# A two-layer decoder step on eight cores: the output norms worked bank by bank, the weight multiplied in before the power, the last output stored from the residual

**Profiler page.** The page is one execution under the profiler, slowest core; times in us unless marked ns, Lnnn a source line. Parts: engine busy times, 40 slices in busy tenths (PEclk is TensorE's granted clock), DMA queues, the critical chain, the costliest instruction groups (busy, mean ns, idle before and its releaser), DMA issues.

```text
span 1703.1 us, 28009 instructions; the slowest of 8 cores (1683.1 to 1703.1 us)
## 1 busy us (share of the span) xinstructions
PE 1629.4 (96%) x10119; PEld 829.1 (49%) x10119; DVE 708.4 (42%) x1215; ACT 620.8 (36%) x1089; POOL 236.0 (14%) x330
## 2 busy tenths in 40 slices
PE   4789999999999999999998999999999999999997
PEld 2345444444456654444443444444445665444443
DVE  3566452112446654121345645333244566511123
ACT  4342351111357673111245335322244677311111
POOL 2120120001122121101112012000112122100000
PEclk9989999999999999999999999999999999999998
DMA  7985163526090085646399364957807307654411
GB/s 160 150 125 81 26 110 52 75 44 94 1 157 6 1 134 96 98 70 118 99 169 187 96 100 68 193 106 158 161 23 102 60 2 113 111 75 72 66 50 51
DMA packets 144186, 155.78 MB, mean 91 GB/s; under 512 B 7394, under 2 KB 137044, under 8 KB 144052
## 3 DMA queue, kind: packets, MB, share of 16 engines
q0 software_dynamic: 116576, 111.47, 44.3%
q1 hardware_dynamic: 27476, 42.53, 8.4%
HBM read 246.89 MB, written 18.55 MB: 156 GB/s over the span
## 4 chain that ended last, share of the span: by engine, by line
PE 83%; DMA 10%; DVE 2%; issue 2%; POOL 1%; ACT 1%; DVEq 0%; POOLq 0%; SPq 0%; ACTq 0%
PE ps L566 81%; DMA t<-sg_w_in 5%; DMA t<-gla_w_in 3%; PE ps L585 2%; DMA yp<-t 1%; DVE t L519 1%; POOL t L542 1%; DVE t L534 1%; DMA t<-xp 1%; ACT t L508 1%; POOL t L593 0%; DVE t L527 0%; DVE t L539 0%; DVEq L1167 0%; ACT L508 0%
## 5 line engine op out<-in xcount | busy, mean ns | idle before, releaser
L566 PE MATMUL ps<-t,t 128*128 128x512 bf16 (+8 forms) x9351 | 1599.4, 334 | 54.1 <-DMA t<-sg_w_in 29.1
L566 PEld LDWEIGHTS ps<-t,t 128*128 128x128 bf16 (+3 forms) x9351 | 784.3, 99 | 832.0 <-issue 76.8
L508 ACT ACTIVATE t<-ps 128x512 bf16<-128x512 f32 (+6 forms) x611 | 358.3, 601 | 793.0 <-PE ps L566 755.7
L519 DVE TENSOR_TENSOR t<-t,ps 128x512 bf16<-128x512 bf16 x188 | 123.1, 657 | 433.0 <-PE ps L566 431.4
L534 DVE SCALAR_TENSOR_TENSOR t<-ps,t,t 128x1024 f32<-128x1024 f32 (+3 forms) x212 | 161.7, 789 | 94.5 <-POOL t L542 51.0
L542 POOL TENSOR_TENSOR t<-t,t 128x1 f32<-128x1 f32 (+2 forms) x170 | 113.6, 670 | 619.9 <-DVE t L527 619.5
L508 ACT ACTIVATE t<-t 128x1024 bf16<-128x1024 f32 (+3 forms) x153 | 119.0, 779 | 202.2 <-DVE t L534 100.9
L519 DVE TENSOR_TENSOR t<-t,t 128x1024 f32<-128x1024 f32 (+7 forms) x208 | 156.3, 770 | 27.9 <-ACT t L508 19.9
L593 POOL DMA_DIRECT2D t<-ffn_w x72 | 63.5, 884 | 643.3 <-PE ps L566 626.7
L519 DVE TENSOR_TENSOR t<-ps,t 128x1024 bf16<-128x1024 bf16 (+2 forms) x84 | 90.2, 1075 | 134.8 <-PE ps L585 101.8
L508 ACT ACTIVATE t<-t,t 128x1024 bf16<-128x1024 f32 (+2 forms) x76 | 94.5, 1245 | 61.4 <-POOL t L542 60.1
(11 more groups left out here) (28 smaller groups left out, 98.1 us busy)
## 6 DMA issues: line engine op xcount, KB each, us to landing
t<-ffn_w POOLq DMA_DIRECT2D x56, 1024.0 KB, 11.2
t<-sg_w_in POOLq DMA_DIRECT2D x16, 1024.0 KB, 24.1
t<-gla_w_in POOLq DMA_DIRECT2D x12, 1024.0 KB, 17.5
t<-xp SPq DMA_DIRECT2D x16, 512.0 KB, 11.6
t<-sg_w_out POOLq DMA_DIRECT2D x8, 1024.0 KB, 14.3
t<-st_in SPq DMA_DIRECT2D x64, 128.0 KB, 3.8
yp<-t SPq DMA_DIRECT2D x16, 512.0 KB, 2.8
sts<-t SPq DMA_DIRECT2D x64, 128.0 KB, 4.6
```

The costliest lines, as they stand in the source:

```text
L508: return e.activation(out=rz(out), in_=rz(in_), func=func, scale=scale, **kw)
L519: return P.op(eng, lambda e: e.tensor_tensor(out=rz(out), in0=rz(a), in1=rz(b), op=op), [a, b], [out], cost, prio=prio)
L566: ins_ = e.matmul(o, rz(l), rz(r), start=a, stop=b)
```

**Timings so far.**

| what | before |
|---|---|
| time, median of 3 runs | 1705.77 us (1704.28 to 1708.86) |
| the profiled execution's own time | 1704.62 us |
| its span on the slowest core | 1703.1 us (other cores from 1683.1 us) |
| TensorE matmuls busy | 1629.4 us, 96% of the span |
| VectorE busy | 708.4 us, 42% |
| ScalarE busy | 620.8 us, 36% |
| GpSimd busy | 236.0 us, 14% |
| granted TensorE clock, this core | 0.99 of full speed |

**Reference program.**

```python
def rms_norm(x, g):
    xf = x.astype(jnp.float32)
    y = xf * lax.rsqrt(jnp.mean(xf * xf, axis=-1, keepdims=True) + EPS)
    return (y * g.astype(jnp.float32)).astype(x.dtype)

for i in range(DEPTH):          # layer 0: spatial gating, layer 1: gated linear attention
    h = rms_norm(x, norm_g[i, 0])
    m = mixer(h)                # of width 1024, by a matmul at its end
    x = x + rms_norm(m, norm_g[i, 1])
    h = rms_norm(x, norm_g[i, 2])
    x = x + rms_norm(swiglu(h, ffn_w13[i], ffn_w2[i]), norm_g[i, 3])
```

**Change tried.**

`norm_out` takes the mean square of a prompt tile in two halves, one for each PSUM bank, and multiplies each half by the weight into `tmp` once the last matmul of the tile is done. After the power one operation multiplies `tmp` by it and adds x. In the last pass the output is written over x and stored from there, the last tile's in two halves. The plan keeps its dependences in PSUM by bank, where before it kept them by buffer of one or two banks. `done` is the operation of the tile's last matmuls.

```diff
+    def parts(self):
+        size = 1024 if self.bf else 512
+        return sum(1 << k for k in range(self.off // size, (self.off + self.n - 1) // size + 1))
...
-            for (u, ue, uw) in b.users:
+            for (u, ue, uw, up) in b.users:
+                if not parts & up:
+                    continue
...
-    def norm_out(T, mb, to=None):
+    def norm_out(T, mb, done, to=None, free=False):
         np_ = T.np_
         c = newstat()
         tr_ = Res("tmp")
         tm = part(tr_, np_, 0, D)
-        src = PV(mb, np_, D)
+        half = lambda k: part(tr_, np_, k * 512, (k + 1) * 512)
         if T is stile:
-            src = tm
             for j in range(4):
                 copy(part(tr_, np_, j * 256, (j + 1) * 256), PV(mb, np_, 256, 0, p0=32 * j))
-        act(small("junk", np_, 0, D), src, AF.Square, scale=1.0 / 32, accum=c(0, np_))
-        ts(c(1, np_), c(0, np_), EPS, None, ALU.add)
-        power(c(2, np_), c(1, np_), np_, 1)
-        stt(tm, src, c(2, np_), gb[0:np_, :], ALU.mult, ALU.mult)
+            act(small("junk", np_, 0, D), tm, AF.Square, scale=1.0 / 32, accum=c(0, np_))
+            ts(c(2, np_), c(0, np_), EPS, None, ALU.add)
+            tt(tm, tm, gb[0:np_, :], ALU.mult)
+        else:
+            jr = Res("junk")
+            for k in range(2):
+                b = PV(mb, np_, 512, k * 512)
+                act(part(jr, np_, k * 512, (k + 1) * 512), b, AF.Square, scale=1.0 / 32, accum=c(k, np_))
+                tt(half(k), b, gb[0:np_, k * 512:(k + 1) * 512], ALU.mult, after=[done])
+            ts(c(2, np_), c(0, np_), c(1, np_), EPS, ALU.add, ALU.add)
+        power(c(3, np_), c(2, np_), np_, 1)
         if to is None:
-            tt(T.x, T.x, tm, ALU.add)
+            stt(T.x, tm, c(3, np_), T.x, ALU.mult, ALU.add)
         else:
-            tt(tm, T.x, tm, ALU.add)
-            store(to, tm, "ys%s" % T.name, np_ * 4096)
+            last = T is tiles[-1] and free
+            for k in range(2 if last else 1):
+                w = slice(k * 512, (k + 1) * 512) if last else slice(0, D)
+                t_ = part(tr_, np_, w.start, w.stop)
+                y_ = T.x[:, w] if free else t_
+                stt(y_, t_, c(3, np_), T.x[:, w], ALU.mult, ALU.add)
+                store(to[:, w], y_, "ys%s%d" % (T.name, k), np_ * 4096)
...
-                norm_out(T, mb, yp[r0:r0 + 128, :])
+                norm_out(T, mb, done, yp[r0:r0 + 128, :], s == NSB - 1)
```

More of the change, by code:

```diff
@@ L57, in __init__, with parts @@
         self.bank, self.n, self.f32, self.make = bank, n, f32, make
+    def parts(self):
+        return 1
 class Plan:
@@ L99, in op @@
             if isinstance(x, (PV, LV)):
-                seen.setdefault(x.bank, False)
+                seen[x.bank] = (seen.get(x.bank, (False, 0))[0], seen.get(x.bank, (False, 0))[1] | x.parts())
             else:
@@ L104, in op @@
             if isinstance(x, (PV, LV)):
-                seen[x.bank] = True
+                seen[x.bank] = (True, seen.get(x.bank, (False, 0))[1] | x.parts())
             else:
@@ L116, in op @@
             deps.add(self.dma_last[dma])
-        for b, wr in seen.items():
+        for b, (wr, parts) in seen.items():
             if not b.users:
@@ L127, in op @@
                 deps.add(u)
-            b.users.append((idx, eng, wr))
+            b.users.append((idx, eng, wr, parts))
         deps.discard(idx)
@@ L159, in schedule @@
         for b in self.res:
-            for (u, _, _) in b.users:
+            for (u, _, _, _) in b.users:
                 b.pre |= mask[u]
         for b in self.res:
-            for (u, _, _) in b.users:
+            for (u, _, _, _) in b.users:
                 for c in ops[u]["banks"]:
@@ L273, in schedule @@
                         if prev is not None:
-                            for (u, ue, uw) in prev.users:
+                            for (u, ue, uw, _) in prev.users:
                                 if not (b.kind == "ps" and ue == PE and o["eng"] == PE):
@@ L515, in vcost, with tt @@
         return 0.16 + n * 0.00052
-    def tt(out, a, b, op, prio=None, eng=DVE):
+    def tt(out, a, b, op, prio=None, eng=DVE, after=()):
         cost = vcost(out, a, b) if eng == DVE else 0.15 + free_of(out) * 0.00215
         return P.op(eng, lambda e: e.tensor_tensor(out=rz(out), in0=rz(a), in1=rz(b), op=op), [a, b], [out], cost,
-                    prio=prio)
+                    prio=prio, after=after)
     def ts(out, a, s1, s2, op0, op1=None, prio=None):
@@ L793, in gating @@
     def gating(s):
+        done = None
         load_gb(0, 1)
@@ L875, in gating @@
                     v = vg[T.name // 4]
-                    mm(PV(mb, 128, 512, nn * 512), [(v[:, kc, colsof(T.name)], W[kc // 8, nn][:, kc % 8, :])
+                    done = mm(PV(mb, 128, 512, nn * 512), [(v[:, kc, colsof(T.name)], W[kc // 8, nn][:, kc % 8, :])
                                                     for kc in range(16)])
@@ L879, in gating @@
                 continue
-            norm_out(T, mb)
+            norm_out(T, mb, done)
             norm_in(T, 1)
     def ffn(s, li, withs):
+        done = None
         for jj in range(6):
@@ L923, in ffn @@
                     g = gTf[T.name // 4]
-                    mm(PV(mb, 128, 512, nn * 512), [(g[:, kc, colsof(T.name)], W[kc // 8, nn][:, kc % 8, :])
+                    done = mm(PV(mb, 128, 512, nn * 512), [(g[:, kc, colsof(T.name)], W[kc // 8, nn][:, kc % 8, :])
                                                     for kc in range(NFF)])
@@ L929, in ffn @@
             if li == 0:
-                norm_out(T, mb)
+                norm_out(T, mb, done)
                 norm_in(T, 2)
             elif T is stile:
-                norm_out(T, mb, ysam[:, :])
+                norm_out(T, mb, done, ysam[:, :], True)
             else:
                 r0 = (s * TPS + T.name) * 128
-                norm_out(T, mb, yp[r0:r0 + 128, :])
+                norm_out(T, mb, done, yp[r0:r0 + 128, :], s == NSB - 1)
                 if s + 1 < NSB:
@@ L963, in out_proj @@
         np_ = T.np_
-        mb = Res("ps", 1 if T is stile else 2)
+        mb, done = Res("ps", 1 if T is stile else 2), None
         if T is stile:
@@ L968, in out_proj @@
             for nn in range(2):
-                mm(PV(mb, np_, 512, nn * 512), [(src[:, kc, 0:np_], W[nn][:, kc, :]) for kc in range(8)])
-        norm_out(T, mb)
+                done = mm(PV(mb, np_, 512, nn * 512), [(src[:, kc, 0:np_], W[nn][:, kc, :]) for kc in range(8)])
+        norm_out(T, mb, done)
         norm_in(T, 3)
```

**After the run.** About level: a run takes 0.42% less time than it did.

The changed kernel takes 0.9958 of the time before (95% interval 0.9949 to 0.9967), which is 7.2 us of about 1707 us. A second comparison gave 0.9952 (0.9935 to 0.9969). The medians of all 20 runs, 1707.76 us before and 1702.37 us after, include executions in which one half of the chip ran at a lower clock; the ratios and every other time in this text leave these out. Without them the median after is 1700.6 us. The forecast was 1699.0 us, from a sum of 6.7 us.

A forecast was written before the change was run, and what follows sets the result against it. TensorE was taken to bound the kernel, its matmuls busy for 96% of the span, so gains come only where the norm ends last. 4.2 us at the end plus 2.5 us inside made 6.7 us: 1699.0 us, range 1693.5 to 1704.

The forecast's parts named there:

- sum of 6.7 us: Whole kernel: 4.2 us less at the end plus 2.5 us inside, giving 1699.0 us.
- the stretch behind the last matmul: End of the kernel: the wait for the work tile's store goes, ending near 1695.2 instead of 1699.3 us, 4.2 us less.
- The prediction's sum for this stretch: After the last matmul: two multiplies of 0.66 us each, sum of squares 0.5, power and hops 0.55 to 0.9, add 1.35 us.
- the half square hides beside the two multiplies: Last tile's norm: the half square runs beside two multiplies of 0.66 us each, adding no time of its own.
- Inside, the count: TensorE's waits, mostly at stage ends: norm chain about 1.5 us shorter, work tile held through the power; 2.5 us counted.
- nothing between the two passes: Between the two passes: stores still come from the work tile, so no gain expected.
- its way to a slower kernel: Attention: work tile's longer hold or blocked multiply delays VectorE, 0.6 us on each of 16 tiles; about 1710 us, slower 0.06.
- the direction: Whole kernel: faster 0.61, within 0.3% 0.33, slower 0.06.

**Why the prediction was right.**

**The end gave 4.2 us, the main part of the gain, and this is shown.** The prediction took 4.2 us off the stretch behind the last matmul. It was 12.0 us on every core before and 7.8 us on every core after. The larger piece is the wait for the single work tile, which held a tile's output until its store had landed: with only the store moved to the residual, the norm left as it was, the stretch was 8.8 us, 3.2 us less; with only the norm changed it stayed at 12.1 us, because the last tile's multiply still waited 2.90 us for the previous tile's store. Behind that wait a shorter norm buys nothing at the end. Once it is gone, the new norm gives the other 1.0 us, of which working bank by bank is 0.9 us: the whole change with the norm in one piece had 8.7 us.

The prediction's sum for this stretch was right term by term to a few tenths. Its two half multiplies took 1.7 us from the last matmul instead of 1.3 us, since the second starts only when the half square is read out; the sum of squares, the power and their hops took 0.9 us instead of 1.05 to 1.4 us, and the two half adds 1.42 us as against 1.35 us. The first two misses roughly cancel.

**Why bank by bank pays was only half seen.** The prediction said that the half square hides beside the two multiplies, and so it does, but only because the plan now keeps PSUM dependences by bank. The plan orders ScalarE and VectorE on one buffer even where both only read. With two half operations and dependences by buffer the four ran one behind the other and the end took 9.5 us. The Trainium skill, "PSUM — Partial Sum Buffer", section "PSUM bank collisions raise a hardware error", gives a rule that asks for such an order: "Semaphore-guard PSUM by bank × quadrant (by bank is the simple version), not by address"; its section "Terms" includes reads against reads. No run here shows such an error; in the timelines shown the two engines read different banks or take turns.

**Inside, the count was about 1 us too high and the account was incomplete.** The prediction counted 2.5 us, from a chain about 1.5 us shorter at the stage ends, and nothing between the two passes. At the end of the kernel, where that chain can be measured without the store's wait, the new norm made it 1.0 us shorter (8.8 to 7.8 us). Over 23 executions after and 44 before, the mean span of the eight cores fell from 1694.7 to 1689.1 us, by 5.6 us with a margin of 1.0 us; less the 4.2 us at the end, 1.4 us are left for the inside. The new norm alone, with nothing gained at the end, took 1.5 us off the mean (margin 1.4). The sum of TensorE's idle times that a compute engine ended, or for which the profile names no releaser, in us as a mean over the eight cores of each profiled execution ("second" is the changed kernel in another execution):

| stretch | before | old norm, output from x | after | after, second | new norm, output from work tile |
|---|---|---|---|---|---|
| end of gating, both passes | 3.1 | 3.1 | 0.5 | 0.5 | 0.5 |
| attention, both passes | 3.2 | 3.1 | 4.8 | 4.8 | 4.8 |
| from the first pass to the second | 7.2 | 7.4 | 6.7 | 4.4 | 6.4 |
| all else | 4.9 | 5.0 | 6.0 | 6.0 | 5.6 |
| sum | 18.4 | 18.5 | 17.9 | 15.7 | 17.2 |

The gain behind gating is 2.6 us, at transposes and at one group of matmuls that waited for the last tiles' norm. It needs no halves: in the traces these waits are 0 with the norm in one piece, and 1.1 us with halves and dependences by buffer. On core 0 before, TensorE's timeline has them as (L585 transposes, L566 matmuls, L508 ScalarE)

```profile
213.46 0.61 PE L585 MATMUL ps<-t,t 128*128 128x128 bf16 x8 [1.09 <-ACT t L508]
...
236.39 0.61 PE L585 MATMUL ps<-t,t 128*128 128x128 bf16 x8 [0.71 <-ACT t L508]
...
1051.59 0.61 PE L585 MATMUL ps<-t,t 128*128 128x128 bf16 x8 [0.61 <-ACT t L508]
1052.93 3.66 PE L566 MATMUL ps<-t,t 128*128 128x1 bf16 x18 [0.63 <-ACT t L508]
```

and on core 0 after only the first row below is left of them; but in attention, where five waits of 0.38 to 1.04 us stood before (3.5 us), there are now seven of 0.20 to 1.09 us (4.7 us), among them the other rows (L595 transposes, L576 matmuls, L518 ScalarE, L537 and L544 VectorE):

```profile
227.37 0.61 PE L595 MATMUL ps<-t,t 128*128 128x128 bf16 x8 [0.43 <-ACT t L518]
...
573.82 2.34 PE L576 MATMUL ps<-t,t 128*128 128x256 bf16 x20 [0.94 <-DVE t L544]
577.20 1.03 PE L576 MATMUL ps<-t,t 128*128 128x256 bf16 x8 [1.04 <-ACT t L518]
...
1343.53 2.78 PE L576 MATMUL ps<-t,t 128*128 128x512 bf16 x16 [1.09 <-DVE t L537]
```

The waits from the first pass to the second, where nothing was expected, fell by 0.5 to 2.8 us, too unevenly to be put down to the change, and all else rose by 1.1 us. The new waits in attention, 1.6 us in all, lie where the prediction saw its way to a slower kernel (attention's matmuls behind norm work, 0.6 us on each of 16 tiles, 9.6 us in all). Of the three rows shown, the last fits that by its timeline: VectorE's small operation for attention starts only when a multiply of the next norm is over.

```profile
1342.16 1.23 DVE L529 TENSOR_TENSOR t<-ps,t 128x1024 bf16<-128x1024 bf16 x1 [2.59 <-PE ps L595]
...
1343.30 0.16 DVE L537 TENSOR_SCALAR t<-t 128x4 f32<-128x4 f32 x1
```

The other two end behind attention's own operations. Which of the scheduler's new orders makes each of these waits was not tried.

**About 2 us stay open.** The time is that of the slowest core, and its lead over the mean of the eight shrank from 11.5 us (margin 0.5) to 9.4 us (margin 0.7). Over these executions the slowest core so fell by 7.6 us: 4.2 us at the end, about 1.4 us inside on every core, and some 2 us in this lead; the prediction had no such term. No run gives its cause, but looked at afterwards the runs show what it goes with. The lead was 8.9 to 10.4 us in the four comparisons of kernels that work the norm in halves (the whole change 9.8 and 8.9 us, the new norm alone 10.4 us, dependences by buffer 9.2 us) and 11.3 to 12.8 us without halves (before 11.6 and 11.3 us, old norm with the output from x 12.3 us, norm in one piece 12.8 us), with margins of 0.6 to 1.6 us. That the sum of 6.7 us came so near owes something to chance: the inside was counted about 1 us too high and the lead left out. The cores' spans follow their waits for DMA: in the profiled execution before, the three cores that waited longest for weights (30.7 to 34.0 us) had the three longest spans, above 1700 us. What in the halves would even this out is not shown.

**The range and the chances.** The changed kernel's 23 runs lie between 1694.0 and 1705.7 us, 19 of them in the range of 1693.5 to 1704 us, and the direction was given 0.61 for a gain of over 0.3%. The interval of the ratio, 0.9949 to 0.9967, lies wholly on that side.

**What to carry to other kernels.**

Look first at what follows the last matmul: all of it is time, on every core, and a buffer that is freed only by a store puts the store's landing (2.6 us here) between two tiles. Write the output over a buffer that nothing needs any more, before shortening the arithmetic; with the wait in place the shorter norm gained nothing there. When work on one accumulator is split in halves to let two engines overlap, the dependence tracking has to be split as finely, or the halves run in a row and cost more than the whole (9.5 against 8.7 us here).

**What the runs showed of the hardware.**

Eight cores that run the same program in one execution ended 20 us apart (1683.1 to 1703.1 us before), with granted clocks of 0.990 to 0.995. One profile's slowest core moved by 0.5 us under a change that is worth 7.2 us, so a change of this size is read from a stretch that all cores share, or from the mean of the cores.

Storing the last tile in two halves did not shorten the finish: 3.8 us from the last add to the end of the span with one store of 512 KB and with two of 256 KB. The stores' time from issue to landing, on the slowest core before and after, was 2.6 us for 512 KB at the end, a median of 2.5 us for the two halves, and 1.9 us for the 64 KB of the sample tokens. With the norm in one piece the halves landed in a median of 2.0 us, and the finish was no shorter (3.8 us) there either. The Trainium skill, "DMA: Bandwidth & Descriptors", section "Anatomy of one DMA — SWDGE (gpsimd) path", gives a fixed part of about 2 us for each DMA. These stores are issued on another path than the one described there, but their landing times, 1.9 us for 64 KB and 2.6 us for eight times as much, agree with a cost that is mostly fixed. The halved store alone was not tried.
